# The T and W halves of each inverse level, signalled and added apart, in a hybrid decoder layer on eight cores

**Profiler page.** How to read it: one execution, slowest core, us unless ns; L and a number is a source line. 1 busy time by engine, 2 the same in 40 slices (tenths; PEclk the granted TensorE clock), 3 DMA queues, 4 the chain that set the end, 5 groups by cost and what they waited for, 6 DMA issues and landing times.

```text
span 1342.5 us, 45125 instructions; the slowest of 8 cores (1329.2 to 1342.5 us)
## 1 busy us (share of the span) xinstructions
PE 1190.4 (89%) x17683; PEld 784.4 (58%) x17683; DVE 695.2 (52%) x1544; ACT 597.9 (45%) x1452; POOL 80.9 (6%) x125
## 2 busy tenths in 40 slices
PE   1378888888988999999999999689899999999998
PEld 0166666566666777777677776444444455465563
DVE  4114657565656666767678677668522221222222
ACT  1276536554654677787777766125511011010110
POOL 1001101002110000000000000300340000000000
PEclk9679889797778899999999999679899999999999
DMA  6907454423220100100000002916892110200101
GB/s 128 166 26 167 89 102 87 77 66 119 68 94 18 34 19 19 35 19 19 19 19 19 3 3 84 218 65 201 209 217 49 65 61 1 94 1 32 63 1 63
DMA packets 33506, 95.31 MB, mean 71 GB/s; under 512 B 4624, under 2 KB 7824, under 8 KB 31632
## 3 DMA queue, kind: packets, MB, share of 16 engines
q0 software_dynamic: 17168, 36.37, 15.5%
q1 hardware_dynamic: 16128, 55.96, 12.6%
HBM read 111.90 MB, written 16.78 MB: 96 GB/s over the span
## 4 chain that ended last, share of the span: by engine, by line
PE 82%; issue 6%; DVE 5%; DMA 4%; ACT 2%; POOL 0%; DVEq 0%; POOLq 0%; ACTq 0%
PE ps L986 19%; PE ps L758 13%; PE ps L996 9%; PE ps L767 6%; PE ps L842 4%; PE ps L956 4%; PE ps L858 3%; PE ps L856 3%; PE ps L811 3%; DMA arena<-w_in 2%; DMA arena<-w_ada 2%; PE ps L916 2%; PE ps L895 2%; PE ps L697 1%; PE ps L712 1%
## 5 line engine op out<-in xcount | busy, mean ns | idle before, releaser
L986 PE MATMUL ps<-arena 128*128 128x384 bf16 (+1 forms) x1408 | 249.7, 341 | 0.3 <-issue 0.3
L758 PE MATMUL ps<-arena 128*128 128x256 bf16 x1472 | 203.6, 288 | 18.1 <-DMA arena<-w_in 10.1
L986 PEld LDWEIGHTS ps<-arena 128*128 128x128 bf16 x1408 | 138.0, 98 | 111.6 <-issue 2.4
L1161 ACT ACTIVATE arena<-ps 128x384 f32<-128x384 f32 (+1 forms) x88 | 45.5, 517 | 293.3 <-PE ps L986 293.3
L758 PEld LDWEIGHTS ps<-arena 128*128 128x128 bf16 x1472 | 141.9, 103 | 47.8 <-issue 18.7
L1456 DVE TENSOR_TENSOR arena<-arena,ps 128x384 bf16<-128x384 f32 (+1 forms) x88 | 51.8, 588 | 194.8 <-PE ps L986 190.3
L996 PE MATMUL ps<-arena 128*128 128x512 bf16 x572 | 124.1, 379 | 0.0
L1343 DVE TENSOR_TENSOR arena<-arena,ps 128x512 bf16<-128x512 bf16 x128 | 87.7, 685 | 49.4 <-PE ps L858 49.0
L1047 ACT ACTIVATE arena<-ps,arena 128x128 bf16<-128x128 bf16 x256 | 92.3, 475 | 34.1 <-PE ps L744 34.1
L858 PE MATMUL ps<-arena 64*64 64x32 bf16 x2560 | 100.9, 183 | 6.7 <-issue 3.3
L1053 ACT ACTIVATE arena<-ps 128x256 bf16<-128x256 f32 x156 | 59.5, 385 | 101.1 <-PE ps L758 79.4
(11 more groups left out here) (179 smaller groups left out, 1749.5 us busy)
## 6 DMA issues: line engine op xcount, KB each, us to landing
arena<-x SPq DMA_DIRECT2D x45, 512.0 KB, 4.0
arena<-w_ada POOLq DMA_DIRECT2D x12, 1024.0 KB, 9.7
x_rows<-arena SPq DMA_DIRECT2D x13, 512.0 KB, 3.0
arena<-x_rows SPq DMA_DIRECT2D x13, 512.0 KB, 3.2
y<-arena SPq DMA_DIRECT2D x13, 512.0 KB, 2.6
arena<-w_gate POOLq DMA_DIRECT2D x22, 256.0 KB, 10.6
arena<-w_up POOLq DMA_DIRECT2D x22, 256.0 KB, 10.5
arena<-w_down POOLq DMA_DIRECT2D x22, 256.0 KB, 17.9
```

Source lines behind the costliest of these rows:

```text
L758: ins = mm(pt[:, 0:w], win3[:, kc, c0:c0 + 128], hT3[n % 2][:, kc, 0:w], kc == 0, kc == 7)
L986: ins = e.matmul(v3(pt[:, 0:size * 128], size), lhsT=blocks[k][:, kc, :], rhs=oT4[:, t0:t0 + size, kc, :], start=kc == 0, stop=kc == 7)
```

**Starting point.**

- time, median of 3: 1343.81 us
- span of the profiled execution, slowest core (core 3): 1342.5 us
- span of core 0 (even): 1342.5 us
- span of all cores: 1329.2 to 1342.5 us
- PE, DVE, ACT busy on core 3: 89%, 52%, 45%
- core 3, 500 to 700 us: PE, DVE, ACT busy of 200 us: 194.86, 140.41, 146.22 us
- core 3, 500 to 700 us: granted clock: 0.99 of full speed
- core 0, 300 to 500 us: PE, DVE, ACT busy of 200 us: 186.38, 148.25, 130.06 us
- core 0, 300 to 500 us: granted clock: 0.97 of full speed
- first matmul of the SwiGLU gate and up projections, core 0: at 792.27 us

**Task.**

```python
    kb = k * beta[..., None]
    A = jnp.where(strict, jnp.einsum('bhncd,bhnsd->bhncs', kb, k) * decay, 0.0)
    L = A + jnp.eye(CHUNK, dtype=A.dtype)
    rhs = jnp.concatenate([v * beta[..., None], kb * jnp.exp(G)[..., None]], axis=-1)
    sol = lax.linalg.triangular_solve(L, rhs, left_side=True, lower=True, unit_diagonal=True)
...
    def step(S, inp):
        u_c, w_c, qk_c, qd_c, kd_c, dec_c = inp
        v_new = u_c - jnp.einsum('bhcd,bhde->bhce', w_c, S)
        o = jnp.einsum('bhcd,bhde->bhce', qd_c, S) + jnp.einsum('bhcs,bhse->bhce', qk_c, v_new)
        S = S * dec_c[..., None, None] + jnp.einsum('bhcd,bhce->bhde', kd_c, v_new)
        return S, o
...
        h2 = rms_norm(x, norm2_w[l]) * (1.0 + scale2) + shift2
        ffn = (jax.nn.silu(h2 @ w_gate[l]) * (h2 @ w_up[l])) @ w_down[l]
        x = x + gate2 * ffn
```

**Modification.** At levels 1 to 4 TensorE first makes all 16 matmuls of the T half into bank 0 and signals, then the 16 of the W half into bank 4 and signals again; before, they alternated within bank 0 and one signal followed. VectorE adds T and W in two operations, each behind its own signal. The next p1 waits for the T add, the next p2 for the W add, the state's Wr step for the last W add. Semaphores of their own replace the bank counters. Bank 4 leaves the projection ring, which keeps 5 to 7. Four entries of the place tables move (p2 of level 5 on even cores; p1 of levels 1 and 5 and p2 of level 5 on odd cores). The FFN keeps its eight banks; TensorE waits for the last W add ahead of it.

```diff
-    ('p2', 4): (0.651, 0.725, 2.429, 0.735), ('p2', 5): (1.018, 0.938, 0.136, 0.827), ...
+    ('p2', 4): (0.651, 0.725, 2.429, 0.735), ('p2', 5): (0.950, 0.938, 0.136, 0.827), ...
...
-    if st in ("p1", "p2"):
-        return [(st, "l")]
...
-    rings = {"l": [0], "c": [1], "r": [2, 3], "d": [4, 5, 6, 7]}
+    rings = {"c": [1], "r": [2, 3], "d": [5, 6, 7]}
...
                 elif st == "p1":
                     lv = s[2]
-                    pt, _, filled = fill(s)
-                    bank_read(("T0", n) if lv == 1 else ("p2", n, lv - 1))
+                    i = rank[s]
+                    pt = ps[0]
+                    if lv == 1:
+                        bank_read(("T0", n))
+                    if i:
+                        e.wait_ge(s_tadd, i - i // 5)
+                        e.wait_ge(s_q, i)
...
                 elif st == "p2":
...
-                    bank_read(("p1", n, lv))
+                    if i:
+                        e.wait_ge(s_wadd, i)
+                    e.wait_ge(s_q, i + 1)
+                    if lv < 5:
+                        for k in range(8):
+                            hs = slice(k * 64, (k + 1) * 64)
+                            for R in PAR:
+                                ins = mm(packed(pt[R, k * 32:(k + 1) * 32], lv), W[R, hs], even(Q[lv][R, hs], lv), True, True)
+                        ins.then_inc(s_p2t, 1)
                     for k in range(8):
                         hs = slice(k * 64, (k + 1) * 64)
-                        ks = slice(k * 32, (k + 1) * 32)
-                        ws = slice(256 + k * 32, 256 + (k + 1) * 32)
-                        if lv < 5:
-                            for R in PAR:
-                                mm(packed(pt[R, ks], lv), W[R, hs], even(Q[lv][R, hs], lv), True, True)
                         for R in PAR:
-                            ins = mm(packed(pt[R, ws], lv), Q[lv][R, hs], oddc(W[R, hs], lv), True, True)
-                    ins.then_inc(filled, 1)
+                            ins = mm(packed(ps[4][R, 256 + k * 32:256 + (k + 1) * 32], lv), Q[lv][R, hs], oddc(W[R, hs], lv), True, True)
+                    ins.then_inc(s_p2w, 1)
...
                     if lv < 5:
-                        t4 = tw_cols(TW[n % 3], slice(0, 128), lv)
-                        tt(t4, t4, pt[:, :].rearrange("p (two k b) -> p two k b", two=2, b=BS[lv]), ALU.add).then_inc(freed, 1)
-                    else:
-                        w3 = oddc(TW[n % 3][:, 512:1024], lv)
-                        tt(w3, w3, packed(pt[:, 256:512], lv), ALU.add).then_inc(freed, 1)
+                        t3 = even(TW[n % 3][:, 0:512], lv)
+                        tt(t3, t3, packed(pt[:, 0:256], lv), ALU.add)._wait_ge(s_p2t, i - i // 5 + 1).then_inc(s_tadd, 1)
+                    w3 = oddc(TW[n % 3][:, 512:1024], lv)
+                    tt(w3, w3, packed(ps[4][:, 256:512], lv), ALU.add)._wait_ge(s_p2w, i + 1).then_inc(s_wadd, 1)
```

More of the change, by code:

```diff
@@ L78 @@
     ('o2', 1): (None, None, 0.694, 0.856, None, None), ('oT',): (None, None, 0.379, 0.750, None, None), ('on',): (None, None, 0.191, 0.414, None, None),
-    ('ored',): (None, None, 0.022, -0.161, None, None), ('osq',): (None, None, -0.016, -0.314, None, None), ('p1', 1): (-0.110, -0.082, -0.002, -0.412, -0.466, -0.309),
+    ('ored',): (None, None, 0.022, -0.161, None, None), ('osq',): (None, None, -0.016, -0.314, None, None), ('p1', 1): (-0.110, -0.082, -0.002, -0.360, -0.466, -0.309),
     ('p1', 2): (0.296, 0.008, 0.121, 0.196, 1.053, 0.095), ('p1', 3): (0.513, 0.156, 0.384, 0.348, 0.795, 0.129), ('p1', 4): (0.681, 0.243, 0.519, 0.614, 0.878, 0.208),
[1 row of a table removed]
[1 row of a table added]
     ('p2', 2): (0.424, 0.094, 0.220, 0.235, 0.385, 0.104), ('p2', 3): (0.620, 0.174, 0.478, 0.548, 0.835, 0.157), ('p2', 4): (0.760, 0.283, 0.635, 0.736, -0.187, 0.228),
[1 row of a table removed]
[1 row of a table added]
     ('pj', 10): (0.037, None, 1.198, None, -0.158, None), ('pj', 11): (0.898, None, 0.818, None, 0.282, None), ('pj', 2): (None, None, 0.164, None, None, None),
@@ L497, in build_program @@
             sem(n) for n in ("X", "minabs", "expab", "softplus", "lss", "knorm", "sp", "g", "lsk", "lhilo", "dkd", "eg", "kds")]
+        s_p1, s_q, s_p2t, s_tadd, s_p2w, s_wadd = [sem(n) for n in ("p1_filled", "q_written", "p2_t_filled", "t_added", "p2_w_filled", "w_added")]
         s_Z, s_W0, s_r, s_Sdec, s_Sb, s_osq, s_oss, s_ro, s_on = [
@@ L515, in packed @@
             return ap.rearrange("p (k b) -> p k b", b=BS[lv])
[L517 to L522, removed]
         def sync_program(e, o):
@@ L842, in pe_program @@
                             ins = mm(packed(pt[R, k * 32:(k + 1) * 32], lv), MT[n % 2][R, hs], even(T[R, hs], lv), True, True)
-                    ins.then_inc(filled, 1)
+                    ins.then_inc(s_p1, 1)
                 elif st == "p2":
                     lv = s[2]
-                    pt, _, filled = fill(s)
+                    i = rank[s]
+                    pt = ps[0]
                     T = TW[n % 3][:, 0:512]
                     W = TW[n % 3][:, 512:1024]
-                    bank_read(("p1", n, lv))
+                    if i:
[7 more added lines that the diff above has]
+                        ins.then_inc(s_p2t, 1)
                     for k in range(8):
                         hs = slice(k * 64, (k + 1) * 64)
-                        ks = slice(k * 32, (k + 1) * 32)
-                        ws = slice(256 + k * 32, 256 + (k + 1) * 32)
-                        if lv < 5:
-                            for R in PAR:
-                                mm(packed(pt[R, ks], lv), W[R, hs], even(Q[lv][R, hs], lv), True, True)
                         for R in PAR:
-                            ins = mm(packed(pt[R, ws], lv), Q[lv][R, hs], oddc(W[R, hs], lv), True, True)
-                    ins.then_inc(filled, 1)
+                            ins = mm(packed(ps[4][R, 256 + k * 32:256 + (k + 1) * 32], lv), Q[lv][R, hs], oddc(W[R, hs], lv), True, True)
+                    ins.then_inc(s_p2w, 1)
                 elif st == "kS":
@@ L874, in pe_program @@
                     pt, _, filled = fill(s)
-                    bank_read(("p2", n, 5))
+                    e.wait_ge(s_wadd, rank[("p2", n, 5)] + 1)
                     e.wait_ge(s_r, rank[("kS", n, c)] + 1)
@@ L972, in pe_program @@
                     ins.then_inc(filled, 1)
+            e.wait_ge(s_wadd, 5 * part.nt)
             for tg, size in enumerate(part.sizes):
@@ L1332, in dve_program @@
                     lv = s[2]
-                    pt, _, freed = have(s)
-                    tt(v3(even(Q[lv][:, :], lv), 1) if False else even(Q[lv][:, :], lv).rearrange("p (h k) b -> p h k b", h=8),
+                    pt = ps[0]
+                    e.wait_ge(s_p1, rank[s] + 1)
+                    tt(even(Q[lv][:, :], lv).rearrange("p (h k) b -> p h k b", h=8),
                        pt[:, 0:256].rearrange("p (h k b) -> p h k b", h=8, b=BS[lv]),
-                       nmlv[lv].rearrange("p (k b) -> p k b", b=BS[lv]).unsqueeze(1).to_broadcast([128, 8, 32 // BS[lv], BS[lv]]), ALU.mult).then_inc(freed, 1)
+                       nmlv[lv].rearrange("p (k b) -> p k b", b=BS[lv]).unsqueeze(1).to_broadcast([128, 8, 32 // BS[lv], BS[lv]]), ALU.mult).then_inc(s_q, 1)
                 elif st == "p2":
                     lv = s[2]
-                    pt, _, freed = have(s)
-                    bank_read(("p2", n, lv - 1) if lv > 1 else ("T0", n))
-                    if lv < 5:
-                        t4 = tw_cols(TW[n % 3], slice(0, 128), lv)
-                        tt(t4, t4, pt[:, :].rearrange("p (two k b) -> p two k b", two=2, b=BS[lv]), ALU.add).then_inc(freed, 1)
-                    else:
-                        w3 = oddc(TW[n % 3][:, 512:1024], lv)
-                        tt(w3, w3, packed(pt[:, 256:512], lv), ALU.add).then_inc(freed, 1)
+                    i = rank[s]
+                    pt = ps[0]
+                    if lv == 1:
+                        bank_read(("T0", n))
+                        e.wait_ge(s_W0, 2 * rank[("W0", n)] + 2)
+                    else:
+                        e.wait_ge(s_tadd, i - i // 5)
+                        e.wait_ge(s_wadd, i)
+                    if lv < 5:
+                        t3 = even(TW[n % 3][:, 0:512], lv)
+                        tt(t3, t3, packed(pt[:, 0:256], lv), ALU.add)._wait_ge(s_p2t, i - i // 5 + 1).then_inc(s_tadd, 1)
+                    w3 = oddc(TW[n % 3][:, 512:1024], lv)
+                    tt(w3, w3, packed(ps[4][:, 256:512], lv), ALU.add)._wait_ge(s_p2w, i + 1).then_inc(s_wadd, 1)
                 elif st == "kS":
```

**Forecast.** It took TensorE's fixed-order level chain (p1, Q, p2, add) as what matters, with even cores' smaller saving deciding. There 4 us saved and 2 given back made 1342 us, range 1330 to 1355.

**After the run.** The kernel now needs 3.9% more time.

The changed kernel takes 1397.32 us (median of 4 runs, 1396.88 to 1397.55) against 1344.26 us of the kernel before, measured beside it: a ratio of 1.0387, 95% interval 1.037 to 1.0404. It is 53 us slower, and the forecast of 1342 us (1330 to 1355) missed.

What follows compares the result with a forecast made beforehand.

Steps and rivals of the forecast that it cites:

- the lost bank: Projections, scores and transposes share three PSUM banks instead of four; TensorE stands where ScalarE or VectorE lags: 1 us net, even core.
- The rival: Third bank not enough: one ring step in twenty stands 0.5 us, 13 us less 4 saved, 1353 us; slower by over 0.5%: 0.25.
- The saving of the split: Next p1 needs only the T half, ready sooner: some 18 us saved on an odd core, about 4 on an even one.
- The smaller saving decides: Even and odd cores end at the same time, so the even core's saving of about 4 us sets the kernel's gain.
- The second add: VectorE adds T and W separately at four of five levels: 20 us more on odd, 12 on even cores; charged 1 us.

**Why the prediction was wrong.**

**The main cause of the outcome: the lost bank.** The kernel before with only its projection ring cut from four PSUM banks to three took 1385.6 us against 1346.5, ratio 1.028: 39 of the 53 us. By medians of four cores it put 37 us on the even cores, which end last, and 27 on the odd ones. The prediction charged three banks with 1 us net on an even core. That is the step that failed, and no row stood behind that 1 us. The waits in the trace before could not give it: on core 0 the users of the ring waited 0.8 us for evictions by ScalarE with four banks, and 33.2 us with three. The hold times were there to be read: in the trace before, too, ScalarE takes eight operations, 2.9 us, to empty one set of transposes, while TensorE goes through the next steps of the ring (1.04 us a projection) in fixed order. With three banks the third step behind the transposes finds its bank full; in one such place of the changed kernel the window projection started 0.15 us after the last of the eight. One such eviction on core 0 of the kernel before (start us, length us):

```profile
462.25 2.90 ACT L1047 ACTIVATE arena<-ps,arena 128x128 bf16<-128x128 bf16 x8
```

**The rival had the right cause and a third of its size.** It named "the third bank is not enough" and came to 1353 us, from one step in twenty standing for 0.5 us, 13 us. The lost bank cost 37 us on even cores, and the waits for ScalarE's evictions, 33.2 us on core 0, cover nearly all of it. From the first tile to the last on core 0 (windows of the kernel before, of three banks alone, and of the changed kernel, in this order, then core 2 of the kernel before; stretch and its length in us, busy us and instructions of PE, PEld, DVE, ACT and POOL, granted clock, DMA share, GB/s)

```profile
123.00:656.00 533.00, 494.49 (x9756) 371.34 (x9794) 374.52 (x865) 335.79 (x858) 23.47 (x18) 0.97 0.20 54
```

```profile
127.00:692.00 565.00, 505.18 (x9798) 368.99 (x9796) 376.02 (x866) 338.00 (x858) 24.10 (x18) 0.97 0.20 51
```

```profile
127.00:712.00 585.00, 511.97 (x9756) 377.49 (x9794) 380.64 (x933) 339.35 (x858) 25.58 (x21) 0.95 0.18 50
```

```profile
123.00:656.00 533.00, 501.42 (x9796) 373.52 (x9795) 376.68 (x865) 334.74 (x857) 25.01 (x20) 0.97 0.20 54
```

On core 0 TensorE's idle time goes from 38.5 to 59.8 and 73.0 us, and its busy time from 494.5 to 505.2 and 512.0 us. The steps are the same in all of them, but the traces of core 0 before and after the change lack some 40 matmul records that the one with three banks has (9756 against 9798), and a missing record counts as idle time: a window projection is 1.67 us long with seven records and 1.89 us with eight. Core 2 of the kernel before has them (9796), with 501.4 us busy and 31.6 idle. Against it the three banks alone add 28 us of idle time and 4 us of busy time. With three banks alone the granted clock, a mean over its two levels (1.2 and 2.4 GHz), stays at 0.97, in the changed kernel it is 0.95, where the busy time is 17.5 us above that of the kernel before at the same number of records. The Trainium skill, in "TensorE: Matmul & The Clock Gate", section "A second HAM failure mode: psum-queue depth-cycling", describes a kernel in which TensorE idles briefly between groups as it cycles through PSUM banks, and the clock swings between its two levels; the 0.95 of the changed kernel agrees in kind, but the bank's loss was there at an unchanged mean of 0.97, as idle time, so the clock is not its main part here.

**A term that the prediction did not have: the four moved places.** The prediction listed no price for them. Moved alone, with four banks and the joint add, they took the kernel to 1382.2 us against 1346.0 (ratio 1.028), +11 us on even cores and +34 on odd ones; with three banks +13 and +33. The mechanism is the same on both kinds of core: a step that needs bank 0 emptied by VectorE now stands directly behind the step that filled it. On odd cores p1 of level 5 moved from 0.770 to 0.638 of a slot, directly behind p2 of level 4 at 0.635 (a slot is one tile's turn in the order), and TensorE's wait for the joint add in tiles 15 to 28 of core 3 rose from 1.0 to 7.6 us. On even cores, which set the end, the entry that moved is p2 of level 5, from 1.018 to 0.950, directly ahead of the next tile's p2 of level 1. That p2 then waits for VectorE's add of level 5: nine times, 11.5 us in all on core 0 with the places alone moved, and not at all in the kernel before or with three banks alone. The changed kernel has the same nine waits, 11.7 us, ahead of its T half. There, by the code, the T half of level 1 needs nothing of the add that it waits for, which empties bank 4 and writes the W of the tile before; what leaving that wait out would gain by itself was not measured.

**The saving of the split: there on odd cores, nil on even ones.** The prediction had some 18 us on an odd core and 4 us on an even one, from starting p1 on the T half alone. Between two kernels that differ in the split alone (three banks, moved places) it took the odd cores from 1400.1 to 1365.6 us, 34.5 us, and the even ones from 1391.9 to 1393.6, nothing or a small loss. In the state-only tiles of the odd cores, whose order the moved places leave alone, the same pair gives 346.7 against 331.6 us: 15 us. The waits that were counted went there as forecast: on core 3 before, up to tile 15, p1 waited 8.2 us for the joint add and 6.2 us for the W add of level 5.

```profile
PE ps L842 <- DVE arena L1343: 8.2, 22, 0.5
PE ps L842 <- DVE arena L1346: 6.2, 7, 0.9
```

In the changed kernel neither is among the seven largest waits of that stretch, the smallest of which is 2.4 us. In the tiles behind, it repairs part of what the moved places do (390.6 to 377.1 us), which the prediction could not have counted.

**The smaller saving decides: right.** The kernel ends when its slowest core does, and the even cores, where the split buys nothing and the bank is used most, ended last: 1393.6 against 1365.6 us.

**The second add: about right.** The prediction had 12 us more of VectorE's time on an even core. On core 0 the joint adds and those of level 5 took 51.9 and 7.9 us; the T and W adds of the changed kernel take 31.6 and 39.4 us, 11.2 us more. What that costs TensorE, 1 us by the prediction, no run separates; of the busy shares that it rested on, VectorE's are 50 to 80% in the slices of the stage, not 60 to 80%.

The account on even cores is bank +37, places +13, split +2; on odd cores +27, +33 and -34.5. These are steps of one path from the kernel before to the changed one, so they must add up to the measured +51 and +26. What shows that they are costs of their own is the other order: places at four banks +11 and +34, then the bank with the places moved +39 and +26, nearly the same. These are medians of one profiled execution each, and the odd cores of that with three banks alone were the slowest of its four. By medians over all cores of each kind and all executions timed the account is bank +39, places +15, split -1 on even cores (1338.5, 1377.8, 1393.0, 1392.4 us) and +21, +34, -30 on odd ones (1342.6, 1363.5, 1397.3, 1366.9 us); the reading is the same.

Open: what the split is worth with four banks and no other cost. With four banks given back and the W half sharing the two banks of the tile's preparation the kernel took 1372.1 us, but there T0 and the transposes of k and v waited 5.8 and 6.5 us for the W add; in the state steps' bank it took 1450.2 us. W beside T in bank 0, added apart, was not tried. The Trainium skill forbids adding T while TensorE writes W there, in "PSUM — Partial Sum Buffer", section "PSUM bank collisions raise a hardware error": two engines must not touch one bank in the same quadrant of partitions at once, and the hardware does not stall but raises an error. No run here shows that. The split with the old places was not tried either: its signals are counted in the new order of steps.

**What to carry to other kernels.**

A trace without waits for a buffer doesn't say that one buffer fewer is enough. List for each user of the ring how long it holds its bank, the wait in the evicting engine's queue included, and compare the longest with the time in which TensorE reaches the step that wants the bank; or run the kernel with the shorter ring and nothing else, which is one line and showed 39 of the 53 us here.

A change that also moves steps in a hand-tuned order has a price for that alone, where a step comes to stand directly behind the one whose bank or result it needs: five hundredths to a third of a slot moved cost 11 us on one kind of core and 34 on the other. And a saving has to be priced on the core that ends last.

**What was not expected of the hardware.**

The same order of steps in the same stretch can vary by several microseconds. Tiles 0 to 15 of the odd cores run the same order before and with the moved places: on core 3 they took 343.9 us in one and 336.7 in the other, at a granted clock of 0.87 and 0.89; the medians of four cores, 343.5 and 342.2 us, agree.

Short waits can come with a loss beyond their length, but need not. With the moved places alone core 3 idled 16.8 us more in tiles 15 to 28, and on top of it the same matmuls took 11.2 us longer, at a mean clock of 0.95 instead of 0.99. With three banks alone an even core idled some 28 us more at an unchanged 0.97, and the matmuls took 4 us longer. Why the clock fell in the one and not in the other is open.
